# Twelve of the twenty late adaLN blocks are computed at the norms and routings instead of in the input-projection loop

## The chip, the cores and the metric

The kernel runs on one core of one Trainium2 chip, all data in 32-bit floats. The metric is the device time of one execution in microseconds (us); the kernel before takes 1853.38 us, the median of 3 runs (1850.69 to 1853.59).

## The reference, cut to what matters

One inference step over 576 tokens (512 of a prompt, 8 sequences of 8 samples), width 1024, two layers. Layer 0 mixes tokens with a gated delta rule, layer 1 with a complex-diagonal state-space model (S5); each is followed by a mixture of 16 experts, of which every token uses two:

```python
for i in range(2):
    shift, scale, gate = ada_mod(c, w_mod_mix[i], b_mod_mix[i])     # silu(c) @ w + b, three parts of 1024
    hn = rmsnorm(x, norm_mix[i]) * (1.0 + scale) + shift
    x = x + gate * (gdn_mixer(hn, ...) if i == 0 else s5_mixer(hn, ...))
    shift, scale, gate = ada_mod(c, w_mod_ffn[i], b_mod_ffn[i])
    hn = rmsnorm(x, norm_ffn[i]) * (1.0 + scale) + shift
    x = x + gate * hier_moe(hn, ...)        # routing, 16 experts, two per token
y = rmsnorm(x, norm_final)
```

The four calls of `ada_mod` depend on the nine vectors c alone (one of the prompt, eight of the samples), so they can be computed at any time before their use. Number them m = 0 (delta layer), 1 (first experts), 2 (S5), 3 (second experts). Each has 3 x 1024 outputs and is computed in six blocks of 512, called (m, 0) to (m, 5): blocks 0 and 1 are the shift, 2 and 3 the scale, 4 and 5 the gate.

## The kernel before, in words

Activations lie as 128 partitions by 8 column blocks by 576 tokens. Weights stream from memory through a ring of six slots of 1 MB (1024 KB); `ring_units` (L127) lists their order, and `load(n)` (L476) on SyncE's queue first waits until TensorE has read the unit n - 6 and then issues the load. SyncE carries out its list strictly in order, so a load that waits holds up all that stands behind it, stores too. Five engines run own programs, held together by semaphores.

One adaLN block is: two ring units of 1 MB; `adaln` (L667) on TensorE, 8 matmuls of 32 columns of silu(c) against 512 outputs, four of them side by side in the array; a copy of the result to memory on chip by ScalarE (`modulation`, L1239); `adaln_turn` (L679), 4 matmuls that turn it so that outputs lie on partitions; and on VectorE the addition of the bias (`modulation`, L1557), which after block 3 of an m also makes the scale ready for the norm (`mod_ready`).

The stages in order: the first norm; a loop of 32 input projections (`project`, L627, 16 matmuls each), in which projections 0 to 23 also pass a convolution and, for 0 to 15, an l2 normalisation on VectorE, ScalarE and GpSimd; the delta rule; the output projection w_out; norm 1; routing and experts of layer 0; norm 2; S5 with its GLU; norm 3; routing and experts of layer 1; norm 4. Blocks (0, 0) to (0, 3) are computed ahead of the loop. The other twenty, the list `LATE` (L52), are spread over the loop: iteration m of the loop turns block m - 1 of the list and computes block m, for m below 20.

`norm_sums(i)` (L636) is the sum of squares on TensorE. ScalarE takes the root, VectorE the reciprocal (L1503), VectorE scales x by it (L1511), and ScalarE and VectorE apply scale and shift; only then has TensorE input for the next stage. `route` (L865) computes the routing logits, turns the tokens (L874) and at last ranks them (L882, L885); VectorE works out the row of every token, GpSimd scatters the tokens by expert to memory (ten indirect transfers of half a megabyte in `scatter`, L2190), and SyncE loads each expert's chunk of tokens (`xc`, L492) once all of that has landed. `moe_loads` (L484) first issues the six weight units of the first two experts, then waits for the scatters, then loads the first two chunks. After the experts, `gather` (L2202) fetches the two results of each token, tile by tile, ScalarE and VectorE weigh and add them (L1214, L1963), and TensorE turns them back. The end of `moe_loads` (L542) holds SyncE until the results of the fourth token tile are combined; then the loads of the next stage are issued.

Of the kernel before, what the change touches and what calls it, by code (L numbers as in the profile page):

```python
# [51 lines left out]
LATE = [(0, 4), (0, 5)] + [(m, nb) for m in range(1, 4) for nb in range(6)]  # L52
# [74 lines left out]
def ring_units():  # L127

    out = [("mod", 0, u) for u in range(8)]
    for m in range(32):  # L130
        if m % 2 == 0:
            out.append(("w_in", 0, m // 2))
        if m < N_LATE:
            out += [("mod", LATE[m][0], 2 * LATE[m][1] + kh) for kh in range(2)]
    out += [("w_out", 0, u) for u in range(4)]
    out += [("moe", 0, u) for u in range(3 * E)]
    out += [("s5in", 0, u) for u in range(4)] + [("glu", 0, u) for u in range(8)]
    out += [("moe", 1, u) for u in range(3 * E)]
    return out
# [3 lines left out]
def trunk(nc, d, o, book):  # L143
    units = ring_units()
    unit_no = {u: n for n, u in enumerate(units)}
    with ExitStack() as ctx:
# [3 lines left out]
        def sem(name):  # L150
            return ctx.enter_context(nc.semaphore(name))
# [98 lines left out]
        turns = sflat[:, 768:928].rearrange("p (k q) -> p k q", k=5)  # L250
# [54 lines left out]
        s5_b_ready = sem("s5_b_ready")  # L305
        b_in, a_pad_ready, z_ready, zt_ready = sem("b_in"), sem("a_pad_ready"), sem("z_ready"), sem("zt_ready")
# [44 lines left out]
        def at(label):  # L351

            return book.get(("at", label), 1)
# [103 lines left out]
        def _(sp):  # L457
# [26 lines left out]
            def moe_loads(layer):  # L484
# [57 lines left out]
                sp.wait_ge(combined, at(f"o{layer}_3"))  # L542
# [27 lines left out]
            for n in range(unit_no["w_out", 0, 0], unit_no["moe", 0, 0]):  # L570
                load(n)
# [3 lines left out]

            sp.wait_ge(acc_full, filled("suS7"))
            moe_loads(0)
            for n in range(unit_no["s5in", 0, 0], unit_no["glu", 0, 0]):
                load(n)
# [29 lines left out]
        def _(pe):  # L609
# [57 lines left out]
            def adaln(m, nb):  # L667

                ps = begin(f"ada{m}_{nb}")
                for kh in range(2):  # L670
                    n = unit_no["mod", m, 2 * nb + kh]
                    w = weights(n).rearrange("p (k c) -> p k c", k=4)
                    for k in range(4):
                        mm = pe.matmul(ps[32 * k:32 * k + 32, 0, :], c32[:, 4 * kh + k, :], w[:, k, :],
                                       start=(kh == 0), stop=(kh == 1), skip_group_check=True)
                    book["unit_read", n] = state["n"]
                mm.then_inc(acc_full, 1)

            def adaln_turn(m, nb):  # L679
# [4 lines left out]
                src = m_sb[4 if (m, nb) in LATE else nb]  # L684
# [3 lines left out]
                mm.then_inc(acc_full, 1)  # L688

# [175 lines left out]
            def route(layer, i):  # L865
# [20 lines left out]
                mm.then_inc(acc_full, 1)  # L886

# [228 lines left out]
            norm_sums(1)  # L1116
            route(0, 1)
            moe(0)
            norm_sums(2)
            s5()  # L1120
            norm_sums(3)
            route(1, 3)
# [5 lines left out]
        def _(act):  # L1128
# [8 lines left out]
            def norm(i, m):  # L1137
# [14 lines left out]
                if m is None:  # L1152
                    return
                act.wait_ge(mod_ready, at(f"mod{m}"))
# [84 lines left out]
            def modulation(m, nb):  # L1239
                act.wait_ge(acc_full, filled(f"ada{m}_{nb}"))  # L1240
                late = (m, nb) in LATE
                if late and (m, nb) != LATE[0]:

                    act.wait_ge(acc_full, filled("adaT%d_%d" % LATE[LATE.index((m, nb)) - 1]))
                act.activation(m_sb[4 if late else nb], buf(f"ada{m}_{nb}")[:, 0, :], ACT.Copy).then_inc(
# [177 lines left out]
            route(0)  # L1423
            moe(0)
# [55 lines left out]
            route(1)  # L1480
            moe(1)
# [4 lines left out]
        def _(dve):  # L1486
# [14 lines left out]
            def norm(i, m):  # L1501
                dve.wait_ge(act_drained, at(f"read:ssq{i}"))
                step(dve.reciprocal(rb[:, :], rb[:, :]))  # L1503
                if m is None:
# [102 lines left out]
            step(dve.tensor_copy(li, s5t[:, 3, :]))  # L1607

# [239 lines left out]
            def moe(layer, i, m):  # L1848
# [68 lines left out]
                dve.wait_ge(routed, layer + 1)  # L1917

# [404 lines left out]
```

## Time and profile before

| | us |
|---|---|
| median of 3 runs | 1853.38 |
| the profiled execution's own time | 1851.25 |
| its span | 1849.5 |
| TensorE busy in the span | 1557.0 (84%) |
| VectorE busy | 764.8 (41%) |
| ScalarE busy | 402.7 (22%) |
| mean granted TensorE clock | 0.904 |
| moved by DMA | 281.58 MB, mean 152 GB/s |

All rows are from one profiled execution; times are from the start of its span. The time that a run reports is 1.75 us more than the span. In 40 slices of 46 us TensorE is 90% busy or more in most, with hollows at the routings (slices 18 to 19 and 33, around 840 to 910 us and 1510 to 1560 us), after the first experts, and at the very end. The TensorE clock that the chip grants is full (1.0, 2.4 GHz) where TensorE works without a pause and one half (1.2 GHz) in the hollows.

### The profile page before, as it was taken

The numbers are of one execution on the slowest core, as the hardware profiler recorded it, in microseconds if no ns is written. First come the engines' busy times: TensorE is split into PE (matmuls) and PEld (weight loads), VectorE is DVE, ScalarE is ACT, GpSimd is POOL, SyncE is SP. The second block draws the span as 40 slices with busy tenths as digits, with TensorE's granted clock in tenths as the row PEclk, the third lists the DMA queues.
The fourth block names the chain that finished last, engine by engine and source line by source line (L and its number), as shares of the span: only waits on it lengthen the run. The fifth ranks groups of instructions, "written<-read, shape, count | busy, mean of one in ns | idle before, by whom it ended". The sixth has DMA issues, their size and how long they took to land.

```text
span 1849.5 us, 23850 instructions
## 1 busy us (share of the span) xinstructions
PE 1557.0 (84%) x9862; PEld 1240.9 (67%) x9862; DVE 764.8 (41%) x1242; ACT 402.7 (22%) x533; POOL 187.4 (10%) x190
## 2 busy tenths in 40 slices
PE   3899999968988888895399984899899953999954
PEld 2577777748888874474388874677777743888744
DVE  1567775046565514314411114969921131111105
ACT  2345542012221100003011102345210040111002
POOL 0011112013222204000200002000000002000011
PEclk9899999979999965698599996999999985999986
DMA  6555558400000062110399965000302103899833
GB/s 258 234 236 228 227 227 323 178 1 1 1 1 1 1 193 85 52 68 23 136 344 355 354 230 216 29 0 1 138 24 75 68 23 136 324 357 357 309 146 125
DMA packets 66344, 281.58 MB, mean 152 GB/s; under 512 B 7248, under 2 KB 23888, under 8 KB 42576
## 3 DMA queue, kind: packets, MB, share of 16 engines
q1 hardware_dynamic: 60720, 260.41, 37.5%
q0 software_dynamic: 5536, 19.93, 3.1%
q8 instruction: 64, 1.05, 0.2%
q14 instruction: 24, 0.20, 0.0%
HBM read 228.57 MB, written 51.74 MB: 152 GB/s over the span
## 4 chain that ended last, share of the span: by engine, by line
PE 47%; DVE 8%; ACT 3%; DMA 3%; issue 3%; POOL 1%; SPq 0%; POOLq 0%; DVEq 0%; ACTq 0%
PE acc L632 14%; PE acc L900 13%; PE acc L908 7%; PE acc L1030 2%; PE acc L818 1%; PE acc L652 1%; PE acc L996 1%; ACT hT L1157 1%; POOL xs L2198 1%; DMA yT<-xs 1%; PE acc L643 1%; PE acc L1107 1%; DVE rb L1503 1%; PE acc L838 1%; DVE zT L1926 1%
## 5 line engine op out<-in xcount | busy, mean ns | idle before, releaser
L632 PE MATMUL acc<-hT,ring 128*128 128x288 f32 x1792 | 443.3, 409 | 13.9 <-ACT hT L1157 11.7
L632 PEld LDWEIGHTS acc<-hT,ring 128*128 128x128 f32 x1792 | 339.8, 191 | 124.0 <-issue 17.7
L900 PEld LDWEIGHTS acc<-zT,ring 128*128 128x128 f32 x2176 | 254.7, 196 | 20.3 <-issue 14.4
L900 PE MATMUL acc<-zT,ring 128*128 128x128 f32 x2176 | 255.6, 279 | 4.6 <-ACT zT L1187 2.3
L908 PE MATMUL acc<-ring,zT 128*128 128x512 f32 x272 | 124.9, 602 | 8.6 <-DVE zT L1926 3.1
L1926 DVE TENSOR_TENSOR zT<-zT,acc 128x256 f32<-128x256 f32 x32 | 13.5, 422 | 240.8 <-ACT zT L1192 240.8
L908 PEld LDWEIGHTS acc<-ring,zT 128*128 128x128 f32 x272 | 48.9, 189 | 64.4 <-issue 62.1
L1931 DVE COPY yT<-acc 128x1024 f32<-128x1024 f32 x32 | 39.2, 1225 | 124.8 <-PE acc L908 124.8
L722 PE MATMUL acc<-ring,hT 128*128 128x128 f32 (+1 forms) x640 | 76.7, 273 | 9.7 <-POOL hT L2175 9.7
L1766 DVE TENSOR_TENSOR ring<-ring,acc 128x512 f32<-128x512 f32 (+1 forms) x94 | 61.7, 669 | 56.0 <-PE acc L722 53.2
L891 PE MATMUL acc<-cst,yT 128*128 128x128 f32 x272 | 37.2, 282 | 54.6 <-DMA yT<-xs 54.6
L1192 ACT ACTIVATE zT<-acc 128x256 f32<-128x256 f32 x32 | 12.3, 385 | 317.6 <-PE acc L900 317.6
L722 PEld LDWEIGHTS acc<-ring,hT 128*128 128x128 f32 (+1 forms) x640 | 73.0, 190 | 10.3 <-POOL hT L2175 9.9
L891 PEld LDWEIGHTS acc<-cst,yT 128*128 128x128 f32 x272 | 32.1, 146 | 56.1 <-issue 53.2
L632 PE MATMUL acc<-yT,ring 128*128 128x288 f32 x256 | 65.1, 419 | 1.8 <-DVE yT L1808 1.8
L2198 POOL DMA_INDIRECT xs<-big,row_of x20 | 19.2, 961 | 421.3 <-DVE row_of L1916 415.8
L632 PEld LDWEIGHTS acc<-yT,ring 128*128 128x128 f32 x256 | 50.4, 197 | 16.9 <-DVE yT L1808 2.6
L1656 DVE RECIPROCAL yT<-yT 128x576 f32<-128x576 f32 x16 | 60.0, 3753 | 0.6
L961 PE MATMUL acc<-cst,big 128*128 128x128 f32 (+1 forms) x80 | 18.0, 405 | 46.0 <-DVE big L1963 46.0
L2175 POOL TENSOR_TENSOR hT<-hT,cst 128x1024 f32<-128x1024 f32 (+1 forms) x17 | 37.7, 2216 | 176.6 <-DVE hT L1705 78.0
L1644 DVE SCALAR_TENSOR_TENSOR big<-yT,extra,big 128x512 f32<-128x512 f32 x72 | 54.1, 752 | 2.5
L996 PE MATMUL acc<-hT,ring 128*128 128x288 f32 x224 | 54.5, 406 | 0.0
(412 smaller groups left out, 2078.1 us busy)
## 6 DMA issues: line engine op xcount, KB each, us to landing
ring<-in_w SPq DMA_DIRECT2D x102, 1024.0 KB, 7.9
ring<-in_w_mod_mix SPq DMA_DIRECT2D x24, 1024.0 KB, 8.8
ring<-in_w_mod_ffn SPq DMA_DIRECT2D x24, 1024.0 KB, 7.8
yT<-xs SPq DMA_DIRECT2D x34, 512.0 KB, 8.7
ring<-in_w_in SPq DMA_DIRECT2D x16, 1024.0 KB, 10.7
ys<-yT SPq DMA_DIRECT2D x32, 512.0 KB, 8.1
xs<-S SPq DMA_DIRECT2D x3, 4096.0 KB, 33.0
ring<-in_glu SPq DMA_DIRECT2D x8, 1024.0 KB, 9.0
```

The lines of the kernel that those rows point to most:

```text
L632: mm = pe.matmul(ps[:, b, 0:HT], w[:, k, :], rhs[:, k, HT * b:HT * b + HT], start=(k == 0), stop=(k == KD - 1))
L722: mm = pe.matmul(out[:, h, :], lhsT[:, 4 * b + h, :], rhs[:, 4 * b + h, :], start=True, stop=True, skip_group_check=True)
L891: mm = pe.transpose(xt[:, k, :], x[:, P * k:P * (k + 1)], cst[:, IDENT, :])
L900: mm = pe.matmul(acc[:, H_ACC, x, P * f:P * (f + 1)], wv[:, f, k, :], xt[:, k, :], start=(k == 0), stop=(k == KD - 1), skip_group_check=True)
L908: mm = pe.matmul(y[:, b, :], hd[:, P * f:P * (f + 1)], w2[:, D * f + 512 * b:D * f + 512 * (b + 1)], start=(f == 0), stop=(f == 1))
L996: mm = pe.matmul(ps[:, r, 0:4 * NCK].rearrange("p (j c) -> p j c", j=4), zt[:, r, 7 - tau, :], uv[:, tau], start=(tau == 0), stop=(tau == 7))
L1644: step(stt(dst, raw[m % 2][:, j:j + SEQ], cw[:, m, j:j + 1], dst, ALU.mult, ALU.add))
L1656: step(dve.reciprocal(ln[(m - 3) % 2], ln[(m - 3) % 2]))
L1766: ins = tt(old, old, bank(name, b, n), ALU.subtract)
L1931: dve.tensor_copy(yc[j], acc[:, Y_ACC + j].rearrange("p b c -> p (b c)")).then_inc(yc_ready, 1)
L2175: tt(um(AB, t, n), um(AT, t, n), bc(cst[0:n, LEV + l, 0:n], 1, H), ALU.mult).then_inc(a_block_ready, up(a_block_ready, f"ab{t}_{l}"))
L2198: pool.indirect_dma_start(xs[:, :], bass.IndirectOffsetOnAxis(ap=row_of[0:n, k, t:t + 1], axis=0), htok[t][0:n, :], None).then_inc(scatter ...
```

## The change

The twelve blocks of m = 2 and m = 3 leave the loop; `LATE` keeps eight. Blocks (2, 0) and (2, 1) are computed behind the sums of norm 1, (2, 2) to (2, 5) behind the ranking of the first routing; (3, 0) and (3, 1) behind the sums of norm 2; (3, 2) and (3, 3) behind the sums of norm 3, (3, 4) and (3, 5) behind the second ranking. In the ring their units stand behind w_out, ahead of the S5 input weights and behind the GLU weights. In norms 1 to 3 VectorE handles the turned blocks after its reciprocal and before it scales x, and ScalarE copies them after its root. Their homes are the state buffer S; for norm 3 ScalarE therefore waits until the S5 states, which also lie there, are stored. silu(c) is copied to `s5t`, since its old home is overwritten. The end of `moe_loads` waits for the gathers of the first tile only.

```diff
@@ -49,7 +49,10 @@
 NLEV = 7
 
 
-LATE = [(0, 4), (0, 5)] + [(m, nb) for m in range(1, 4) for nb in range(6)]
+LATE = [(0, 4), (0, 5)] + [(1, nb) for nb in range(6)]
+ROUTE_MODS = [(2, nb) for nb in range(6)]
+TAIL_MODS = [(3, 0), (3, 1)]
+LAST_MODS = [(3, nb) for nb in range(2, 6)]
 N_LATE = len(LATE)
 IDENT, TRIU, TRIU8, ONES8, MISC, LEV = 0, 1, 2, 3, 4, 5
 N_CONST = LEV + NLEV
@@ -133,8 +136,11 @@
         if m < N_LATE:
             out += [("mod", LATE[m][0], 2 * LATE[m][1] + kh) for kh in range(2)]
     out += [("w_out", 0, u) for u in range(4)]
+    out += [("mod", m, 2 * nb + kh) for m, nb in ROUTE_MODS for kh in range(2)]
     out += [("moe", 0, u) for u in range(3 * E)]
+    out += [("mod", m, 2 * nb + kh) for m, nb in TAIL_MODS for kh in range(2)]
     out += [("s5in", 0, u) for u in range(4)] + [("glu", 0, u) for u in range(8)]
+    out += [("mod", m, 2 * nb + kh) for m, nb in LAST_MODS for kh in range(2)]
     out += [("moe", 1, u) for u in range(3 * E)]
     return out
 
@@ -247,7 +253,17 @@
         fin_p = sflat[:, 0:64].rearrange("p (r q) -> p r q", r=2)
         fin_s = sflat[:, 64:576].rearrange("p (r q b) -> p r q b", r=2, q=NPAIR)
         aim = sflat[:, 704:768].rearrange("p (r q) -> p r q", r=2)
-        turns = sflat[:, 768:928].rearrange("p (k q) -> p k q", k=5)
+        turns = eflat[:, 424:584].rearrange("p (k q) -> p k q", k=5)
+        c32_kept = s5t[:, :, :]
+
+        def turn_source(m, nb):
+
+            for run in (ROUTE_MODS, TAIL_MODS, LAST_MODS):
+                if (m, nb) in run:
+                    i = run.index((m, nb)) % 2
+                    return sflat[:, 512 * i:512 * i + 512]
+            return m_sb[4 if (m, nb) in LATE else nb]
+
         phase = gt[:, :, :, :].rearrange("p a t h -> p (a t h)")[:, 0:384].rearrange("p (l k q) -> p l k q", l=6, k=2)
 
         htok = [big[:, D * t:D * (t + 1)] for t in range(5)]
@@ -303,6 +319,7 @@
         s5_angle_ready = sem("s5_angle_ready")
         gate_args_ready = sem("gate_args_ready")
         s5_b_ready = sem("s5_b_ready")
+        silu_c_kept = sem("silu_c_kept")
         b_in, a_pad_ready, z_ready, zt_ready = sem("b_in"), sem("a_pad_ready"), sem("z_ready"), sem("zt_ready")
         mag_ready, c_packed, ca_zeroed, ca_ready = sem("mag_ready"), sem("c_packed"), sem("ca_zeroed"), sem("ca_ready")
         ca_read = sem("ca_read")
@@ -539,7 +556,7 @@
                     for p in range(2):
                         overflow_load(i * 2 + p, p, again=True)
 
-                sp.wait_ge(combined, at(f"o{layer}_3"))
+                sp.wait_ge(gathered[0], at(f"g{layer}_0"))
 
             for n in range(unit_no["w_in", 0, 0]):
                 load(n)
@@ -567,15 +584,17 @@
             sp.wait_ge(dve_drained, at("S3"))
             sp.dma_start(o["p_delta"], S[:, :, :]).then_inc(stored, up(stored, by=16))
 
-            for n in range(unit_no["w_out", 0, 0], unit_no["moe", 0, 0]):
+            for n in range(unit_no["w_out", 0, 0], unit_no["w_out", 0, 0] + 4):
                 load(n)
             for h in range(H):
                 sp.wait_ge(dve_drained, at(f"snew{h}"))
                 sp.dma_start(o["s_delta"][h], snew[h % 2]).then_inc(snew_out[h % 2], up(snew_out[h % 2], by=16))
 
             sp.wait_ge(acc_full, filled("suS7"))
+            for n in range(unit_no["w_out", 0, 0] + 4, unit_no["moe", 0, 0]):
+                load(n)
             moe_loads(0)
-            for n in range(unit_no["s5in", 0, 0], unit_no["glu", 0, 0]):
+            for n in range(unit_no["moe", 0, 0] + 3 * E, unit_no["glu", 0, 0]):
                 load(n)
 
             sp.wait_ge(x_ready, at("x2_4"))
@@ -671,7 +690,8 @@
                     n = unit_no["mod", m, 2 * nb + kh]
                     w = weights(n).rearrange("p (k c) -> p k c", k=4)
                     for k in range(4):
-                        mm = pe.matmul(ps[32 * k:32 * k + 32, 0, :], c32[:, 4 * kh + k, :], w[:, k, :],
+                        kept = c32 if m == 0 or (m, nb) in LATE else c32_kept
+                        mm = pe.matmul(ps[32 * k:32 * k + 32, 0, :], kept[:, 4 * kh + k, :], w[:, k, :],
                                        start=(kh == 0), stop=(kh == 1), skip_group_check=True)
                     book["unit_read", n] = state["n"]
                 mm.then_inc(acc_full, 1)
@@ -681,11 +701,19 @@
                 pe.wait_ge(act_drained, at(f"read:ada{m}_{nb}"))
                 out = flatbuf(f"adaT{m}_{nb}", 4, 9)
                 begin(f"adaT{m}_{nb}")
-                src = m_sb[4 if (m, nb) in LATE else nb]
+                src = turn_source(m, nb)
                 for j in range(4):
                     mm = pe.matmul(out[:, j, :], src[:, P * j:P * j + P], cst[:, MISC, 48:57],
                                    start=True, stop=True, skip_group_check=True)
                 mm.then_inc(acc_full, 1)
+
+            def adaln_run(blocks):
+
+                for i, block_ in enumerate(blocks):
+                    adaln(*block_)
+                    if i:
+                        adaln_turn(*blocks[i - 1])
+                adaln_turn(*blocks[-1])
 
             def prepare(t, step_):
 
@@ -884,6 +912,7 @@
                 for t, c0, n in tiles:
                     mm = pe.matmul(ps[:, 1, 0:E], ones[0:n, :], chosen[2][0:n, t, :], start=(t == 0), stop=(t == 4))
                 mm.then_inc(acc_full, 1)
+                adaln_run((ROUTE_MODS if layer == 0 else LAST_MODS)[2:])
 
             def turn_rows(x, xt):
 
@@ -1114,11 +1143,15 @@
                 project(f"w{m}", w[:, m % 2], yT)
                 book["unit_read", n] = state["n"]
             norm_sums(1)
+            pe.wait_ge(silu_c_kept, 1)
+            adaln_run(ROUTE_MODS[:2])
             route(0, 1)
             moe(0)
             norm_sums(2)
+            adaln_run(TAIL_MODS)
             s5()
             norm_sums(3)
+            adaln_run(LAST_MODS[:2])
             route(1, 3)
             moe(1)
             norm_sums(4)
@@ -1151,6 +1184,12 @@
                 act.wait_ge(act_drained, now(act_drained))
                 if m is None:
                     return
+                if i == 1:
+                    act.wait_ge(stored, 16)
+                if i == 3:
+                    act.wait_ge(stored, 48)
+                for block_ in {1: ROUTE_MODS[:2], 2: TAIL_MODS, 3: LAST_MODS[:2]}.get(i, []):
+                    modulation(*block_)
                 act.wait_ge(mod_ready, at(f"mod{m}"))
                 for k in range(KD):
                     act.wait_ge(x_scaled, at(f"npre{i}_{k}"))
@@ -1238,11 +1277,10 @@
 
             def modulation(m, nb):
                 act.wait_ge(acc_full, filled(f"ada{m}_{nb}"))
-                late = (m, nb) in LATE
-                if late and (m, nb) != LATE[0]:
-
-                    act.wait_ge(acc_full, filled("adaT%d_%d" % LATE[LATE.index((m, nb)) - 1]))
-                act.activation(m_sb[4 if late else nb], buf(f"ada{m}_{nb}")[:, 0, :], ACT.Copy).then_inc(
+                for run, homes in ((LATE, 1), (ROUTE_MODS, 2), (LAST_MODS, 2)):
+                    if (m, nb) in run[homes:]:
+                        act.wait_ge(acc_full, filled("adaT%d_%d" % run[run.index((m, nb)) - homes]))
+                act.activation(turn_source(m, nb), buf(f"ada{m}_{nb}")[:, 0, :], ACT.Copy).then_inc(
                     act_drained, up(act_drained, f"read:ada{m}_{nb}"))
                 act.wait_ge(act_drained, now(act_drained))
 
@@ -1421,6 +1459,8 @@
 
             rows_out(0)
             route(0)
+            for block_ in ROUTE_MODS[2:]:
+                modulation(*block_)
             moe(0)
             norm(2, 2)
             for m in range(KD):
@@ -1478,6 +1518,8 @@
             norm(3, 3)
             rows_out(1)
             route(1)
+            for block_ in LAST_MODS[2:]:
+                modulation(*block_)
             moe(1)
             norm(4, None)
 
@@ -1501,6 +1543,8 @@
             def norm(i, m):
                 dve.wait_ge(act_drained, at(f"read:ssq{i}"))
                 step(dve.reciprocal(rb[:, :], rb[:, :]))
+                for block_ in {1: ROUTE_MODS[:2], 2: TAIL_MODS, 3: LAST_MODS[:2]}.get(i, []):
+                    modulation(*block_)
                 if m is None:
                     for k in range(KD):
                         stt(yT[:, k, :], xT[:, k, :], nrm[:, 4, k:k + 1], rb[:, :], ALU.mult, ALU.mult).then_inc(
@@ -1605,6 +1649,9 @@
             step(tt(fz[:, 1, :], t0, t2, ALU.mult))
             step(dve.tensor_copy(lr, s5t[:, 4, :]))
             step(dve.tensor_copy(li, s5t[:, 3, :]))
+            dve.wait_ge(silu_c_ready, at("silu_c"))
+            dve.tensor_copy(c32_kept, c32).then_inc(silu_c_kept, 1)
+            dve.wait_ge(silu_c_kept, 1)
 
             step(dve.memset(gt[:, :, :, :], 0.0))
             dve.wait_ge(acc_full, filled("ba"))
@@ -1915,6 +1962,8 @@
                     step(dve.tensor_reduce(r["row"][:, k, :], r["po"], AX.X, ALU.add))
                 dve.tensor_copy(row_of[:, :, :], r["row"]).then_inc(routed, 1)
                 dve.wait_ge(routed, layer + 1)
+                for block_ in (ROUTE_MODS if layer == 0 else LAST_MODS)[2:]:
+                    modulation(*block_)
 
                 if layer == 0:
                     phases()
```

## Rows read from the trace of the kernel before

**Rows 1.** The page: the chain that ended last, by line.
```profile
PE acc L632 14%; PE acc L900 13%; PE acc L908 7%; PE acc L1030 2%; PE acc L818 1%; PE acc L652 1%; PE acc L996 1%; ACT hT L1157 1%; POOL xs L2198 1%; DMA yT<-xs 1%; PE acc L643 1%; PE acc L1107 1%; DVE rb L1503 1%; PE acc L838 1%; DVE zT L1926 1%
```

**Rows 2.** Timeline of TensorE in the loop: start, length, work, idle before.
```profile
234.12 8.03 PE L632 MATMUL acc<-hT,ring 128*128 128x288 f32 x32
241.98 1.13 PE L1073 MATMUL acc<-yT,ones 128*128 128x288 f32 x4
242.95 0.95 PE L686 MATMUL acc<-cst,rb 128*128 128x9 f32 x8
243.84 1.92 PE L674 MATMUL acc<-ring,zT 128*32 128x512 f32 x16
245.69 8.03 PE L632 MATMUL acc<-hT,ring 128*128 128x288 f32 x32
```

**Rows 3.** Timeline of VectorE and ScalarE in an earlier iteration of the loop.
```profile
108.80 0.60 ACT L1245 ACTIVATE rb<-acc 128x512 f32<-128x512 f32 x1
112.04 0.76 DVE L1657 TENSOR_TENSOR big<-big,yT 128x576 f32<-128x576 f32 x1
...
115.68 0.50 DVE L1642 TENSOR_SCALAR big<-yT,extra 128x512 f32<-128x512 f32 x1 [2.65 <-ACT yT L1277]
...
119.83 3.75 DVE L1656 RECIPROCAL yT<-yT 128x576 f32<-128x576 f32 x1
```

**Rows 4.** Timeline of VectorE in norm 1.
```profile
847.63 3.75 DVE L1503 RECIPROCAL rb<-rb 128x576 f32<-128x576 f32 x1 [7.07 <-ACT rb L1149]
```

**Rows 5.** Timeline of the first routing, from ranking to experts.
```profile
881.53 2.42 PE L885 MATMUL acc<-extra,ones 128*128 128x16 f32 x10
...
890.73 1.20 POOL L2198 DMA_INDIRECT xs<-big,row_of  x1 [155.34 <-DVE row_of L1916]
...
907.03 0.80 SPq L492 DMA_DIRECT2D yT<-xs  x2
...
910.41 1.94 PE L891 MATMUL acc<-cst,yT 128*128 128x128 f32 x8 [26.46 <-DMA yT<-xs]
```

**Rows 6.** Windows: stretch, busy of five engines, then clock, DMA share, GB/s.
```profile
883.00:887.00 4.00, 0.95 (x4) 0.80 (x4) 2.53 (x13) 0.00 (x0) 0.00 (x0) 0.50 0.00 0
899.00:903.00 4.00, 0.00 (x0) 0.00 (x0) 3.55 (x25) 0.00 (x0) 3.08 (x4) 0.50 0.97 377
1142.00:1144.00 2.00, 2.00 (x21) 2.00 (x20) 0.00 (x0) 0.00 (x0) 0.00 (x0) 1.00 1.01 426
```

**Rows 7.** The page: DMA queues of SyncE (q1) and GpSimd (q0).
```profile
q1 hardware_dynamic: 60720, 260.41, 37.5%
q0 software_dynamic: 5536, 19.93, 3.1%
```

**Rows 8.** The chain in order of time: first two experts' hidden layers.
```profile
913.52 10.22 PE acc L900 x64
...
928.49 7.16 PE acc L900 x64
```

**Rows 9.** Timeline of gather and norm sums behind the first experts.
```profile
1117.83 1.15 ACT L1214 ACTIVATE big<-big,extra 128x1024 f32<-128x1024 f32 x1 [15.97 <-DMA big<-ys,row_of]
...
1127.91 1.15 ACT L1214 ACTIVATE big<-big,extra 128x1024 f32<-128x1024 f32 x1 [2.58 <-DMA big<-ys,row_of]
...
1130.63 1.28 DVE L1963 SCALAR_TENSOR_TENSOR big<-big,extra 128x1024 f32<-128x1024 f32 x1
```

**Rows 10.** Timeline of norm 3: its sums, its reciprocal, its scaling.
```profile
1490.60 8.00 PE L643 MATMUL acc<-zT,ones 128*128 128x288 f32 x32 [1.59 <-ACT zT L1144]
...
1503.33 5.44 DVE L1511 TENSOR_TENSOR yT<-xT,rb 128x576 f32<-128x576 f32 x8
```

**Rows 11.** The store of the S5 states by its tile (one transfer, L597).
```profile
DMA to landing us min/median/max: 6.7/6.7/6.7
```

**Rows 12.** Timeline of the second routing: scatter, first chunk's arrival.
```profile
1542.46 1.00 POOL L2198 DMA_INDIRECT xs<-big,row_of  x1 [260.44 <-DVE row_of L1916]
...
1561.92 1.94 PE L891 MATMUL acc<-cst,yT 128*128 128x128 f32 x8 [26.10 <-DMA yT<-xs]
```

## The prediction, made before the changed kernel was run

> **What bounds the kernel now.** I read the chain of waits first, then the timeline of each stage that the change touches, then windows over the same stretches for clock and DMA. The reader is to see in the chain that TensorE carries it and that its largest part is the projections of L632 [rows 1]. In the loop TensorE never waits: matmuls follow each other without an idle bracket, and one iteration with an adaLN block takes 245.69 - 234.12 = 11.57 us [rows 2]. So there every instruction on TensorE costs its full length. The routings are the opposite: TensorE finishes the ranking at 883.95 and has nothing until the first chunk of tokens lands at 910.41, because VectorE works out rows, GpSimd scatters and SyncE loads the chunk [rows 5]. That stretch is bound by the transfers at its end: the DMA engines are 97% busy at 377 GB/s while the scatters run [rows 6]. The question is thus what twelve blocks cost in the new places, in TensorE time and above all in transfers.
>
> **The loop.** Starts are 7.86 us apart for a projection, 0.97 for the l2 sums, 0.89 for a block's turn and 1.85 for its matmuls [rows 2]. Twelve iterations lose turn and matmuls: 12 x 2.74 = 32.9 us. What is late next is VectorE: its part of an iteration begins at 115.68, its reciprocal ends at 123.58, and the product of 0.76 us closes it at about 124.4, 8.7 us in all [rows 3]. TensorE without the block needs 7.86 + 0.97 = 8.83 us, so the loop stays TensorE's by 0.1 us and I take the full 32.9. The 24 unit loads that go leave the weights of w_in with more room.
>
> **Norms 1 and 2.** The units of (2, 0) and (2, 1) are loaded by then, during w_out. TensorE runs two blocks of 1.85 us and two turns of 0.89 us after its sums, 5.5 us; VectorE's reciprocal takes 3.75 us [rows 4] and starts 1.0 us after the sums (in norm 3, whose rows show it: 1503.33 - 3.75 - 1498.60) [rows 10]. It covers all but the end: the second turn is over some 5.7 us after the sums, VectorE adds the bias, and the scaling starts about 1.2 us later than now. Norm 2 is built alike: + 1.2. Without the cover of the reciprocal each would be 6 us.
>
> **The first routing.** Here the number of ring slots decides. Units 10 and 11 of this group wait for the matmuls of (2, 2), which stand behind the ranking; the experts' six units wait for (2, 3), (2, 4) and (2, 5). So eight loads of 1.05 MB, 8.4 MB, start only after 883.95, where the six of the experts are now long done. At the half clock that is granted there [rows 6] a block takes 3.7 us, so the first load is issued at 887.7. From issue to landing a chunk of 0.52 MB takes 910.41 - 907.03 = 3.4 us [rows 5]; at the 426 GB/s of undisturbed weight loads [rows 6] 1.2 us of that is the moving, 2.1 us is fixed, of which I put 1.3 ahead. The 8.4 MB need 19.7 us of the engines. They flow alone from 889.0 until the scatters' data at 892.0 (890.73 + 1.3); 16.7 us are left, and the engines have no free time until the scatters are done. SyncE's chunk loads stand behind the weights on its queue. Only the fixed 2.1 us between the last scatter and the first chunk are filled by the rest of the weights: 16.7 - 2.1 = + 14.6, I take 14.5. The other work of this place is hidden: four blocks and turns on TensorE in an idle 26.5 us; VectorE's four bias additions and then `phases` come before its first product of the experts; ScalarE's copies lie in its idle time. Bounds: + 6, if TensorE is at full clock and the loads begin 5 us sooner with part of the rest overlapping, and + 22, if also the fixed times add up.
>
> No row has both queues moving at once. The Trainium skill (page DMA: Bandwidth & Descriptors, section Queues, rings and completion order) says that each DMA engine takes turns between the queues that have work, packet by packet; that does not change the sum here, since all must pass before the chunk, but it bears on the gather below.
>
> **The gather behind the first experts.** SyncE now goes on when the first tile is gathered, 1117.83 [rows 9], and not when the fourth is combined; it issues four adaLN units and two of the S5 input, 6.3 MB, 14.8 us of engine time, from 1119.1 on, beside the gathers of tiles 1 to 4. Packets of the two queues are alike in size, 260.41 MB in 60,720 (4.3 KB) and 19.93 MB in 5,536 (3.6 KB) [rows 7], so I let them share evenly. Tile 3 lands at 1127.9; its 8.0 us of flow after 1119.1 become 16, it is weighed at about 1137, and VectorE wants it at 1130.63 [rows 9]: 6.4 us late. The engines were not quite full, so I take 5. Bounds: 0, where the gathers go first, and + 13, where the weights do (14.8 less the slack of 1.6). Nothing is gained by the earlier loads, as TensorE does not wait for the S5 weights now. The load of the S5 input matrices b is issued later, after (3, 0), behind two more units; VectorE needs it after norm 2, and I find it there in time within 1 us: 0.
>
> **Norm 3.** ScalarE must not copy (3, 2) into S until the S5 states are stored. SyncE issues these stores behind the two loads of (3, 5), and these wait for the matmuls of (3, 2). The sums end at 1498.60, the block 1.85 us later at 1500.45 [rows 2, 10]. The store of 256 KB is issued 1.3 us after that, as the fourth at about 0.4 us each [rows 5], behind two loads; now, behind one, it took 6.7 us to land [rows 11]. One more megabyte at 426 GB/s adds 2.5, less 0.4 already flowed: stored at 1510.6. Then a copy (0.6) [rows 3], two turns at half clock (1.8 each) and VectorE's four small operations (I put 0.2 each): the scaling starts at 1515.6 instead of 1503.33 [rows 10]. + 12; bounds 8 (full clock, a faster store) and 14. Queued behind ScalarE's wait are both copies and with them both turns, VectorE's scaling, and so everything.
>
> **The second routing.** Only (3, 4) and (3, 5) are behind the ranking, their units already loaded; the first two weight units of the experts go at norm 3, four come after: 4.2 MB, 9.8 us. The ranking ends 6.8 us before the first scatter in the first routing [rows 5], so here at 1535.7; loads flow from 1535.7 + 3.7 + 1.3 = 1540.7, scatters from 1543.8 (1542.46 + 1.3) [rows 12]. 9.8 - 3.1 = 6.7 us, and with even shares the weights are through before the scatters are: + 6.7 until the first chunk's arrival (now 1561.92). Bounds 0 and 10.
>
> **The sum.** - 32.9 + 1.2 + 14.5 + 5 + 1.2 + 12 + 6.7 = + 7.7 us. The profiled execution took 1851.25 us, so it would be 1859.0; that execution lies 2.1 us below the median of 1853.38, on whose scale the forecast is 1861.1.
>
> **Rivals.**
>
> *The transfers do not collide (the other side).* If loads into the ring and row transfers passed the engines together without slowing each other, for instance because one mostly reads memory and the other writes it, the 26.2 us of both routings and the gather vanish: 1853.4 - 32.9 + 2.4 + 12 = 1834.9. It comes out faster by over 0.2% once they cost less than 14.8 us together (26.2 - 7.7 - 3.7). For it: no row has both at once. Against it: the engines show 97% at 377 GB/s with scatters alone and 101% at 426 with loads alone [rows 6], so there is hardly room.
>
> *The gathers starve.* If the loads take most of the engines' turns, the gather costs 13 and the first scatters are last through: 1861.1 + 8 to 10 = 1870. For it: six loads queue at once against one gather at a time; against it: equal packets [rows 7].
>
> *VectorE takes over the loop.* The margin is 0.1 us. If every iteration waits for a copy by ScalarE (0.6 us) [rows 3] after VectorE is free, it takes 8.7 + 0.7 = 9.4 and ten iterations give back 6 us: 1867. Against it: that copy lies in VectorE's idle 2.65 us now [rows 3], and would lie beside its work only if VectorE were late already.
>
> *The blocks keep TensorE's clock up.* The hidden layer of the first expert takes 10.22 us at mostly half clock and 7.16 after [rows 8]; with the turning of the chunk that is about 4 us per routing, and 1.8 us less in norm 3: 1861.1 - 9.8 = 1851 at most, 1856 if one of the three comes. For it: blocks of 512 columns run behind the ranking. The Trainium skill (page TensorE: Matmul & The Clock Gate, table of what to do) advises leaving no idle gaps between bursts. Against it: the blocks end near 900 and the experts start near 925, as long a hole as the 26.5 us after which the clock is half now [rows 5, 6].
>
> **How the numbers follow.** A difference of 0.2%, 3.7 us, is about what a measurement of this kernel can tell from no change. The forecast has 0.55, own range 1854 to 1868; in it I put 0.45 slower, 0.08 the same, 0.02 faster. No collision 0.15 (0.13 faster, 0.02 the same). Starved gathers 0.12, slower. VectorE's loop 0.08, slower. The warm clock 0.10 (0.07 the same, 0.02 slower, 0.01 faster). Together faster 0.16, the same 0.17, slower 0.67. The bounds of the terms all at one end give - 16 and + 28, which will not come together; half of the collision gone gives 1848, starved gathers 1870. The range is 1843 to 1872.
>
> **What the next profile would show.** TensorE's iterations after the eighth at 8.8 us apart, without idle brackets (9.4 would be VectorE's). Scaling in norms 1 and 2 starting 1.2 us later after the sums. The first chunk of tokens landing 41 us after the ranking instead of 26.5, at DMA shares near 1, and 33 instead of 26 in the second. The S5 store landing about 10 us after (3, 2), and the scaling 17 us after the sums. The time between the first gather's landing and norm 2's sums 5 us longer. The forecast is wrong if the chunks arrive as early as now, or if a wait appears in the delta stage, where I expect none.

## The result, and the profile after

The changed kernel is slower: 1862.65 us median (1861.77 to 1863.98, 4 runs) against 1852.04 us for the kernel before (median of 4 runs), a ratio of 1.0058 with a 95% interval of 1.0045 to 1.0071. The profiled execution has a span of 1861.1 us, 11.6 more than before. The work is the same, 9862 matmuls and 281.58 MB; only its places differ.

The chain of the changed kernel, by line. Against [rows 1] two waits for transfers are new among the first eight, the scatters and the gathers:

```profile
PE acc L651 14%; PE acc L929 13%; PE acc L937 7%; PE acc L1059 2%; DMA xs<-big,row_of 2%; PE acc L866 1%; PE acc L846 1%; DMA big<-ys,row_of 1%; PE acc L671 1%; PE acc L1025 1%; ACT hT L1196 1%; POOL xs L2247 1%; DMA yT<-xs 1%; PE acc L662 1%; PE acc L1136 1%
```

The loop, timeline of TensorE in the changed kernel (answers to [rows 2]; line 632 is now 651, 1073 is 1102):

```profile
173.30 7.92 PE L651 MATMUL acc<-hT,ring 128*128 128x288 f32 x32
181.06 1.13 PE L1102 MATMUL acc<-yT,ones 128*128 128x288 f32 x4
182.03 7.92 PE L651 MATMUL acc<-hT,ring 128*128 128x288 f32 x32
```

An iteration is 8.73 us, with no idle bracket. The first matmuls of w_out, in the chain of before and then of after, show what the loop gave:

```profile
773.79 65.14 PE acc L632 x256
```

```profile
740.81 65.30 PE acc L651 x256
```

Norm 1 (timeline of before, then of after, answers to [rows 4]): the scaling by L1555 starts at 819.66, 4.85 us after the reciprocal's start and no longer 3.8:

```profile
851.42 5.44 DVE L1511 TENSOR_TENSOR yT<-xT,rb 128x576 f32<-128x576 f32 x8
```

```profile
814.81 3.75 DVE L1545 RECIPROCAL rb<-rb 128x576 f32<-128x576 f32 x1 [7.07 <-ACT rb L1182]
...
819.43 0.20 DVE L1603 TENSOR_TENSOR modT<-acc,bmod 128x36 f32<-128x36 f32 x1 [0.64 <-PE acc L706]
819.66 5.44 DVE L1555 TENSOR_TENSOR yT<-xT,rb 128x576 f32<-128x576 f32 x8
```

The first routing (timeline, answers to [rows 5]). The ranking ends at 853.24, units 10 and 11 are issued at 856.56, the experts' units from 858.28, the scatters start at 860.03, but the first chunk is issued only at 890.98:

```profile
850.82 2.42 PE L913 MATMUL acc<-extra,ones 128*128 128x16 f32 x10
...
856.56 0.81 SPq L498 DMA_DIRECT2D ring<-in_w_mod_mix  x2
...
858.28 8.13 SPq L498 DMA_DIRECT2D ring<-in_w  x6
...
860.03 1.19 POOL L2247 DMA_INDIRECT xs<-big,row_of  x1 [155.89 <-DVE row_of L1963]
...
890.98 0.80 SPq L509 DMA_DIRECT2D yT<-xs  x2
894.33 1.94 PE L920 MATMUL acc<-cst,yT 128*128 128x128 f32 x8 [26.15 <-DMA yT<-xs]
```

A window in that stretch (answers to [rows 6]; the last three columns are clock, DMA share, GB/s): the engines are still full, though the last scatter had been issued at 871.5:

```profile
879.00:883.00 4.00, 0.00 (x0) 0.00 (x0) 3.51 (x25) 0.00 (x0) 0.00 (x0) 0.50 1.02 425
```

How loads and scatters share the engines, from the DMA view of 867 to 885 (for each queue: packets, MB, share of the 16 engines; q1 is SyncE's, q0 GpSimd's):

```profile
DMA packets 1392, 7.64 MB, mean 424 GB/s; under 512 B 152, under 2 KB 152, under 8 KB 768
q1 hardware_dynamic: 696, 5.11, 67.2%
q0 software_dynamic: 696, 2.52, 34.3%
```

Each queue gets one packet for one of the other's, 696 and 696. Of all these, 152 are under 512 B, 616 from 2 to 8 KB and 624 of 8 KB or more. That fits data packets of 4.1 KB for the scatters (2.52 MB in 616) and of 8.2 KB for the weight loads (5.11 MB in 624), so the loads move two bytes for one of the scatters.

The gather behind the first experts (timeline, answers to [rows 9]). ScalarE's five weighings wait for the tiles, which land at about 1101.1, 1105.0, 1112.2, 1120.7 and 1126.3; norm 2's sums end where L694 begins:

```profile
1101.14 2.78 SPq L498 DMA_DIRECT2D ring<-in_w_mod_ffn  x4
1101.15 1.15 ACT L1253 ACTIVATE big<-big,extra 128x1024 f32<-128x1024 f32 x1 [16.78 <-DMA big<-ys,row_of]
...
1105.01 1.15 ACT L1253 ACTIVATE big<-big,extra 128x1024 f32<-128x1024 f32 x1 [2.71 <-DMA big<-ys,row_of]
...
1112.26 1.15 ACT L1253 ACTIVATE big<-big,extra 128x1024 f32<-128x1024 f32 x1 [6.10 <-DMA big<-ys,row_of]
...
1120.77 1.15 ACT L1253 ACTIVATE big<-big,extra 128x1024 f32<-128x1024 f32 x1 [7.36 <-DMA big<-ys,row_of]
...
1126.31 1.15 ACT L1253 ACTIVATE big<-big,extra 64x1024 f32<-64x1024 f32 x1 [4.40 <-DMA big<-ys,row_of]
...
1142.03 3.64 PE L694 MATMUL acc<-ring,s5t 128*32 128x512 f32 x32
```

Norm 3 (timeline, answers to [rows 10, 11]). The store is issued at 1495.91; ScalarE is held until 1503.16, the scaling starts at 1508.23:

```profile
1484.67 8.00 PE L662 MATMUL acc<-zT,ones 128*128 128x288 f32 x32 [1.60 <-ACT zT L1177]
```

```profile
1495.91 0.65 SPq L616 DMA_DIRECT2D out_s_ssm<-S  x1
...
1503.16 1.23 ACT L1283 ACTIVATE S<-acc 128x512 f32<-128x512 f32 x2 [9.65 <-DMA out_s_ssm<-S]
1503.81 3.58 PE L706 MATMUL acc<-cst,S 128*128 128x9 f32 x16 [7.57 <-ACT S L1283]
...
1508.23 5.44 DVE L1555 TENSOR_TENSOR yT<-xT,rb 128x576 f32<-128x576 f32 x8
```

The second routing (timeline, answers to [rows 12]):

```profile
1538.30 2.42 PE L913 MATMUL acc<-extra,ones 128*128 128x16 f32 x10
...
1544.35 3.21 SPq L498 DMA_DIRECT2D ring<-in_w  x4
...
1571.78 1.94 PE L920 MATMUL acc<-cst,yT 128*128 128x128 f32 x8 [23.21 <-DMA yT<-xs]
```

Put side by side, the same marks of the two traces give the account (each step is how much the distance between neighbouring marks grew):

| mark | before | after | step |
|---|---|---|---|
| w_out starts | 773.79 | 740.81 | -33.0 |
| norm 1, scale and shift start | 852.29 | 820.54 | +1.2 |
| first ranking ends | 883.95 | 853.24 | +1.0 |
| first chunk of tokens landed | 910.41 | 894.33 | +14.6 |
| second expert's hidden layer starts | 928.49 | 911.02 | -1.4 |
| norm 2, sums end | 1149.9 | 1142.1 | +9.7 |
| norm 2, scale and shift start | 1155.48 | 1148.77 | +1.1 |
| norm 3, sums end | 1498.60 | 1492.67 | +0.8 |
| norm 3, scale and shift start | 1504.20 | 1509.11 | +10.8 |
| second ranking ends | 1535.8 | 1540.7 | 0.0 |
| second first chunk landed | 1561.92 | 1571.78 | +5.0 |
| final scaling starts | 1840.35 | 1851.97 | +1.8 |
| sum | | | +11.6 |

### The profile page after: what moved, and what is told of

Same layout as the page of the kernel before. It is cut to its first block, busy times and chain, and to the rows that moved or that the text cites. A ratio compares the mean times of both kernels' runs of the same rounds, so it can differ in the third digit from the quotient of the medians.

```text
span 1861.1 us, 23852 instructions
## 1 busy us (share of the span) xinstructions
PE 1564.5 (84%) x9862; PEld 1245.5 (67%) x9862; DVE 763.8 (41%) x1243; ACT 402.1 (22%) x533; POOL 188.1 (10%) x190
## 2 busy tenths in 40 slices
DMA packets 66344, 281.58 MB, mean 151 GB/s; under 512 B 7248, under 2 KB 23888, under 8 KB 42576
## 4 chain that ended last, share of the span: by engine, by line
PE 48%; DVE 7%; DMA 5%; ACT 3%; issue 3%; POOL 1%; SPq 0%; POOLq 0%; DVEq 0%; ACTq 0%
PE acc L651 14%; PE acc L929 13%; PE acc L937 7%; PE acc L1059 2%; DMA xs<-big,row_of 2%; PE acc L866 1%; PE acc L846 1%; DMA big<-ys,row_of 1%; PE acc L671 1%; PE acc L1025 1%; ACT hT L1196 1%; POOL xs L2247 1%; DMA yT<-xs 1%; PE acc L662 1%; PE acc L1136 1%
## 5 line engine op out<-in xcount | busy, mean ns | idle before, releaser
L651 PE MATMUL acc<-hT,ring 128*128 128x288 f32 x1792 | 441.9, 408 | 9.5 <-ACT hT L1196 7.3
L929 PEld LDWEIGHTS acc<-zT,ring 128*128 128x128 f32 x2176 | 254.6, 196 | 20.2 <-issue 14.4
L920 PEld LDWEIGHTS acc<-cst,yT 128*128 128x128 f32 x272 | 32.1, 146 | 53.1 <-issue 50.0
L990 PEld LDWEIGHTS acc<-cst,big 128*128 128x128 f32 (+1 forms) x80 | 14.4, 222 | 61.7 <-DVE big L2012 45.8
```

The lines of the kernel that those rows point to most:

```text
L651: mm = pe.matmul(ps[:, b, 0:HT], w[:, k, :], rhs[:, k, HT * b:HT * b + HT], start=(k == 0), stop=(k == KD - 1))
L920: mm = pe.transpose(xt[:, k, :], x[:, P * k:P * (k + 1)], cst[:, IDENT, :])
L929: mm = pe.matmul(acc[:, H_ACC, x, P * f:P * (f + 1)], wv[:, f, k, :], xt[:, k, :], start=(k == 0), stop=(k == KD - 1), skip_group_check=True)
```

## The experiments

The theory was that the loss is in transfers: loads that the blocks pull behind the ranking, loads beside the gathers, and a store queued behind loads. The rival was that the blocks themselves, their matmuls, copies, turns and additions at a low clock, cost the time. Times are medians, ratios are against the kernel before, which had 1853.25 us beside e1 to e4 and 1853.5 beside e5 and e6.

**e1, the early release at the gather undone.**

```diff
-                sp.wait_ge(gathered[0], at(f"g{layer}_0"))
+                sp.wait_ge(combined, at(f"o{layer}_3"))
```

> The changed kernel with one line undone: SyncE again waits until the fourth tile is combined before it loads the next stage's weights. Theory (the six loads beside the gathers delay them): the stretch from the first gathered tile to the end of norm 2's sums shrinks from 41.0 us to the 32.1 of before, the time falls by 8 to 10 us to about 1854. Rival (the stretch is longer because TensorE, cold, or the moved blocks are late): nothing moves, 1862. A second rival, that the adaLN units then come too late for norm 2, would show as an idle bracket on TensorE by the DMA ahead of block (3, 0).

Measured: 1851.71 us, 0.9989 of before (0.9980 to 0.9999), 10.9 less than the changed kernel. The timeline of e1: the tiles land 3.0, 6.1, 9.8 and 11.5 us after the first, and from 1102 to 1110 the DMA engines are full with the gathers alone.

```profile
1100.52 1.15 ACT L1253 ACTIVATE big<-big,extra 128x1024 f32<-128x1024 f32 x1 [17.06 <-DMA big<-ys,row_of]
...
1112.05 1.15 ACT L1253 ACTIVATE big<-big,extra 64x1024 f32<-64x1024 f32 x1 [0.61 <-DMA big<-ys,row_of]
1113.83 1.98 SPq L498 DMA_DIRECT2D ring<-in_w_mod_ffn  x4
...
1130.92 3.64 PE L694 MATMUL acc<-ring,s5t 128*32 128x512 f32 x32
```

The sums of norm 2 end 30.4 us after the first tile, in the changed kernel 40.9 and before the change 32.1. Block (3, 0) follows them without an idle bracket, so its units, issued at 1113.83, are in time. The early release bought nothing and cost 10 us; the 8 to 10 us expected were slightly exceeded.

**e6, a smaller dose at the gather.** Two units at the first tile, the other four at the fourth.

```diff
                 sp.wait_ge(gathered[0], at(f"g{layer}_0"))
+                if layer:
+                    return
+                for n in range(unit_no["moe", 0, 0] + 3 * E, unit_no["moe", 0, 0] + 3 * E + 2):
+                    load(n)
+                sp.wait_ge(combined, at(f"o{layer}_3"))
...
-            for n in range(unit_no["moe", 0, 0] + 3 * E, unit_no["glu", 0, 0]):
+            for n in range(unit_no["moe", 0, 0] + 3 * E + 2, unit_no["glu", 0, 0]):
```

> The changed kernel with a smaller dose at the gather: only the first two adaLN units are loaded when the first tile is gathered, the other four units after the fourth tile is combined. Two units are 2.1 MB, 4.9 us of the DMA engines, six are 14.8. Theory (the gathers wait for their share of the engines): they cost up to 4.9 us less the slack of 1.6, so 2 to 4 us against the kernel with the wait restored (1851.7), about 1854 to 1856; norm 2's sums end 44 to 46 us after the last expert store. Rival (it is not the bytes but that SyncE's queue has been released early at all): the full 10 us, 1862.

Measured: 1855.01 us, ratio 1.0011 (1.0001 to 1.0021), 3.3 more than e1. The timeline of e6, where the first tile lands at 1098.96:

```profile
1102.77 1.15 ACT L1258 ACTIVATE big<-big,extra 128x1024 f32<-128x1024 f32 x1 [2.66 <-DMA big<-ys,row_of]
1110.35 1.15 ACT L1258 ACTIVATE big<-big,extra 128x1024 f32<-128x1024 f32 x1 [6.43 <-DMA big<-ys,row_of]
...
1135.41 3.64 PE L699 MATMUL acc<-ring,s5t 128*32 128x512 f32 x32
```

Tile 2 lands 11.4 us after tile 0, 5.3 later than in e1. The two units flow between 1102 and 1111, so nearly all of their 4.9 us of engine time lies ahead of that landing. The gathers were not stopped meanwhile: the DMA view of 1104 to 1110 has 246 of their packets (0.92 MB) beside 223 of the loads (1.61 MB). From the last expert store (1087.74) to the end of the sums it is 47.7 us, e1 has 41.9 and the changed kernel 52.1. The cost follows the bytes (3.3 us of time for two units, 10.9 for six), so the rival of the released queue falls. The time is within the 2 to 4 us expected. The stretch is 5.8 us longer than in e1, where up to 4 were expected; 1.1 of that are the sums themselves, 13.33 us here and 12.26 in e1.

**e2, the stores of the S5 states first.**

```diff
-            for n in range(unit_no["glu", 0, 7] + 1, unit_no["moe", 1, 0]):
+            for n in range(unit_no["glu", 0, 7] + 1, unit_no["moe", 1, 0] - 2):
                 load(n)
             sp.wait_ge(s5_fin_ready, at("s5fin"))
...
             sp.dma_start(o["s_ssm"], fin_s).then_inc(stored, up(stored, by=16))
+            for n in range(unit_no["moe", 1, 0] - 2, unit_no["moe", 1, 0]):
+                load(n)
```

> The changed kernel with the two stores of the S5 states issued ahead of the last two adaLN loads of norm 3. Theory (ScalarE's wait for the stores, behind two loads that wait for block (3, 2), is the 10.8 us of norm 3): ScalarE copies at once, the scaling starts about 5.3 us after the sums, as in norms 1 and 2, or up to 1 us later for the two operations on the scale; the time falls by 9 us to about 1853.5. Rival (the two blocks and turns of TensorE themselves cost it, at the low clock): at most 3 us come back, 1860.

Measured: 1855.29 us, ratio 1.0006 (0.9997 to 1.0016), 7.4 less. The timeline of e2: the sums end at 1493.54, ScalarE copies at 1495.54, the scaling starts at 1499.83.

```profile
1495.54 0.60 ACT L1285 ACTIVATE S<-acc 128x512 f32<-128x512 f32 x1 [1.17 <-PE acc L696]
1497.04 1.95 PE L708 MATMUL acc<-cst,S 128*128 128x9 f32 x16
...
1499.83 5.44 DVE L1557 TENSOR_TENSOR yT<-xT,rb 128x576 f32<-128x576 f32 x8
```

From the end of the sums to the scaling it is 6.3 us instead of 15.6. The same two blocks and turns now cost 1.6 us over the 4.7 of before (1503.33 - 1498.60), so the other 9.3 were the store's place in the queue. Of these, 1.9 us are lost again in the second routing. From the start of scale and shift (1500.71) to the first chunk (1565.28) it is 64.6 us, in the changed kernel 62.7: the logit matmuls and the first turning take 4.07 and 1.94 us at a granted clock of 0.50, where the changed kernel has 3.60 and 1.09, and 0.7 us more pass behind the ranking. That leaves the 7.4 measured, where 9 were expected.

**e3, blocks ahead of the ranking.**

```diff
+                behind = (ROUTE_MODS if layer == 0 else LAST_MODS)[2:]
+                for block_ in behind[:3]:
+                    adaln(*block_)
                 pe.wait_ge(one_hots_ready, layer + 1)
...
-                adaln_run((ROUTE_MODS if layer == 0 else LAST_MODS)[2:])
+                for block_ in behind[3:]:
+                    adaln(*block_)
+                for block_ in behind:
+                    adaln_turn(*block_)
```

> The changed kernel with up to three of the blocks behind the ranking moved ahead of it, into TensorE's idle 8 us (three in layer 0, the two of layer 1); turns stay behind it. Same matmuls, same loads, only earlier. Theory (the loads behind the ranking collide with the scatters): six of eight loads in layer 0 and all four in layer 1 are done before the scatters; from the ranking's end to the first chunk 28 to 30 us instead of 41.2 in layer 0, and 26 instead of 31.1 in layer 1; the time falls by 15 to 18 us to about 1846. Rival (TensorE's blocks at this place and VectorE's bias additions delay the scatters): the gain is under 5 us, since the same instructions remain.

Measured: 1840.87 us, ratio 0.9937 (0.9920 to 0.9953), 21.8 less than the changed kernel, where 15 to 18 were expected. Timeline of e3: three blocks fill TensorE's idle time, the experts' units are issued from 837.33 and the scatters start at 856.59.

```profile
833.62 5.36 PE L694 MATMUL acc<-ring,s5t 128*32 128x512 f32 x48
...
837.33 16.92 SPq L498 DMA_DIRECT2D ring<-in_w  x6
...
847.39 2.42 PE L916 MATMUL acc<-extra,ones 128*128 128x16 f32 x10
...
876.74 1.94 PE L926 MATMUL acc<-cst,yT 128*128 128x128 f32 x8 [15.43 <-DMA yT<-xs]
```

The first chunk reaches TensorE 26.9 us after the ranking's end, and 26.2 in layer 1; before the change it was 26.5 and 26.1, in the changed kernel 41.1 and 31.1. The instructions are the same; when the loads run decides. The two stages give back 14.2 + 4.8 = 19.0 us; the 2.8 more that the median shows are not shown to come from the edit. This trace is already 2.9 us ahead of the changed kernel's at the scaling of norm 1 (816.80 against 819.66), before anything that the edit touches; the seven versions, alike up to there, reach it between 816.80 and 821.33.

**e4, the same blocks without their loads.** The six blocks behind the rankings take a constant on chip as weights; their results are not adaLN's.

```diff
-    out += [("mod", m, 2 * nb + kh) for m, nb in ROUTE_MODS for kh in range(2)]
+    out += [("mod", m, 2 * nb + kh) for m, nb in ROUTE_MODS[:2] for kh in range(2)]
...
+                        rhs = w[:, k, :] if w is not None else cst[:, LEV:LEV + 4, :].rearrange("p l c -> p (l c)")
```

> The changed kernel in which the six blocks behind the two rankings take their weights from a constant on chip, so that their twelve loads are left out (their results are not adaLN's; the matmuls, copies and turns stay). Theory (transfers): ranking's end to first chunk about 26.5 us in both layers as before, the time 18 to 20 us less than the changed kernel, 1843 to 1845. Rival (the blocks' own work on TensorE, ScalarE, VectorE): the chunk still arrives 41 us after the ranking and the time stays near 1862. The S5 gate is another, so the second routing may spread tokens otherwise; only the first routing is then a fair reading.

Measured: 1848.27 us, ratio 0.9972 (0.9959 to 0.9984), 14.4 less, where 18 to 20 were expected. Timeline of e4: all the blocks and turns are still behind the ranking, and the chunk is there after 26.3 us.

```profile
850.15 2.42 PE L915 MATMUL acc<-extra,ones 128*128 128x16 f32 x10
852.50 5.06 PE L695 MATMUL acc<-cst,s5t 128*32 128x512 f32 x32
...
878.87 1.94 PE L922 MATMUL acc<-cst,yT 128*128 128x128 f32 x8 [13.44 <-DMA yT<-xs]
```

So TensorE's, ScalarE's and VectorE's part of these blocks is free there, and all 14.6 us are the loads'. The total is not a clean test. Norm 3 shrinks too: from its sums to scale and shift it is 7.2 us, in the changed kernel 16.4, since the two units that SyncE loads ahead of the S5 stores no longer wait for (3, 2). The second routing gives 4.6 us, and with the first routing's 14.8 that makes 28.7. Against these stand 12.8 more between the second routing's first chunk and the final scaling. SyncE loads weights for three overflow chunks in layer 1 (L543 at 1730.16, 1741.89 and 1759.60), the kernel before for two, and one such chunk takes 14.0 us on the chain (1760.74 to 1774.77). That the other gate caused the third chunk is likely and not shown.

**e5, the three mends together** (the diffs of e1, e2 and e3).

> The three mends together: SyncE waits for the fourth tile again, stores of the S5 states first, blocks ahead of the ranking. Theory (three separate collisions, each in its own stage): the gains add, 10.9 + 7.4 + 21.8 = 40 us off 1862.65, about 1823 to 1826, which is 1.5% faster than the kernel before; left over it before are only norm 1 and 2 (1.2 each), norm 3 (about 2) and a colder TensorE in the routings (1 each). Rival (the mends share a cause, such as TensorE's clock or one DMA backlog that moves on): the sum falls short by 8 us or more, 1831 or above.

Measured: 1824.09 us (1823.21 to 1827.48, 5 runs), ratio 0.9846 (0.9832 to 0.9859); the expected values held and the rival of a shared cause falls. 38.6 us come off the changed kernel, 40.1 were the parts' sum. In its trace the first chunk comes 28.5 us after the first ranking, in e3's 26.9, which is as much as is missing. This version is faster than both kernels.

## Why the prediction was right, point by point

- *The loop, -32.9*: -33.0. The iterations are 8.73 us apart, VectorE did not take over. The rival of VectorE's loop fell.
- *Norms 1 and 2, + 1.2 each*: + 1.2 and + 1.1. The reciprocal covers the blocks as worked out.
- *The first routing, + 14.5*: + 14.6, and e4 shows that it is the loads and nothing else. The chain argued for (units 10 and 11 behind a block behind the ranking, six experts' units behind that, the chunk behind all) is what the timeline shows. One term was wrong, and that the sum met to 0.1 us is luck. I had taken 2.1 us off because the rest of the weights would fill the time between the last scatter and the chunk. They do not: the loads are through by 886, the scatters end last, at 890.6, and the chunk, issued at 890.98, needs its 3.35 us as before. Two things make up for it. The loads had 4.3 us of the engines before the scatters' old start and not 3.0: their data flow from 4.3 us after the ranking (I had put 5.1), and the scatters' data began 8.5 us after it in the kernel before (I had put 8.1). And both queues together took 33.1 us (857.5 to 890.6) for what takes 14.2 (the scatters alone, 892.5 to 906.7) and 19.7 (the loads) apart, 0.8 less.
- *The gather, + 5*: + 9.7. This is the step that was mis-sized: "Packets of the two queues are alike in size [...] so I let them share evenly". From tile 1's landing (1105.0) to tile 3's (1120.7) the gathers moved 2.05 MB of 6.19, a third and not a half. The turns were even, the packets were not: from 1106 to 1118 the gathers have 451 packets with 1.65 MB, the loads 457 with 3.35 MB. The 4.3 KB of [rows 7] is a mean over all that SyncE's queue carries; the weight loads that met the gathers went in packets of 8 KB, the gathers in packets of 4 KB. The Trainium skill (page DMA: Bandwidth & Descriptors, section Queues, rings and completion order) has each engine alternate between queues packet by packet; counted in the profile's packets, this trace agrees. Three more things were otherwise. The 8.0 us of flow that I doubled are 8.8 by my own rows (1127.9 - 1119.1). The wait that ended last was tile 4's, not tile 3's: VectorE took tile 4 up 26.4 us after the first landing (1127.59), before 16.6. And from 1118 to 1124 the full engines moved only 283 GB/s, for a cause that I have not followed. The upper bound of 13 held it.
- *Norm 3, + 12*: + 10.8. The mechanism is shown by e2. The store landed 7.2 us after its issue (1495.91 to about 1503.1), I had put 8.8: one megabyte more ahead of it did not cost the 2.1 us that I had added to the 6.7 of [rows 11], but 0.5.
- *The second routing, + 6.7*: + 5.0; e3 takes it away. The loads were issued at 1544.35, 3.6 us after the ranking, as thought. That 1.7 us less was lost fits the two small terms of the first routing: here too the loads began 4.6 us after the ranking and not 5.0, the scatters' data would have begun some 0.2 us later than I had put, and the engines are fuller with both queues than with one; e3 and e4 do not part the two.
- *Not in the sum*: + 1.0 between norm 1 and the ranking's end, where the same logit matmuls take 4.07 us from 826.66 and took 3.59 from 858.41; the granted clock stays at 0.50 until about 832 there, some 5 us into that work, and before it had risen at about 861, 3 us into it. Another 0.8 in S5, 1.8 after the second chunk (that stretch is 280.2 us; e1, e2, e3 and e5 have 277.8 to 280.9, so this is no more than the spread), and - 1.4 in the first experts. These add to 2.2 us of the 3.9 by which the account exceeds the forecast of 7.7.
- *No collision* was the rival on the other side; e1, e3 and e4 refute it, each in its own place. *Starved gathers* came half true: the gathers got a third of the bytes and the first scatters were last through, but the time was 1862.65. *The warm clock*: the first expert's hidden layer takes 8.83 us and not 10.22, but the clock is at one half from 867 to 895 while TensorE waits, so the blocks do not keep it up; e3, whose hole is as long as before, has 10.25. They do lift it for a while, to 1.0 from about 857 to 866. The 1.4 us are a clock that rose sooner once the experts had begun: to 1.0 at about 900.5, 6 us after TensorE's first work there, where before and in e3 it took 9. Why it did is not shown.

## What to carry to other kernels

A weight block that moves on a streaming ring moves its loads, and with them the loads of whatever stands next in the ring; ask where those land before asking where the matmuls fit. TensorE's idle time behind a ranking was free for matmuls and was the most costly place for loads, since what TensorE waited for there was the end of transfers on full DMA engines; with five of the six blocks ahead of the rankings (e3) the chunks came within 0.5 us of where they had been. When two queues share the engines, compare the packets of the very transfers that will meet, and not the means of the queues. On an in-order queue a store that someone waits for belongs ahead of loads that wait for someone.

## What the runs showed of the hardware

With both queues at work the DMA engines served SyncE's loads and GpSimd's row transfers one packet for one: 696 and 696 from 867 to 885 of the changed kernel, 457 and 451 from 1106 to 1118. The loads' packets were 8 KB and the others 4 KB, so the loads took two thirds of the bytes and of the engines' time (67.2% and 34.3%). The total was 424 and 417 GB/s in these stretches, against at most 377 with scatters alone and 426 with loads alone [rows 6], so the two nearly add in time; from 1118 to 1124 it was 283 with the engines just as full. Row transfers that were issued while loads filled the engines began late: the first scatter's data came about 4.7 us after its issue (860.03), before the change 1.8. A store of 256 KB behind two loads of 1 MB landed 7.2 us after its issue, and 6.7 behind one [rows 11].

The granted clock was not full wherever TensorE worked without a pause: in the ranking of the kernel before, matmuls followed each other for 8 us up to 883.95 and the clock stayed at 0.50.
